# Scaled expert outputs added to token rows in memory by indexed accumulating transfers

### What is the reference?

```python
g_prob = softmax(t @ w_rg + b_rg)                 # 4 groups, top 1
g_w, g_top = top_k(g_prob, 1)
top_v, top_i = top_k(e_sel, 2)                    # 8 experts of the group, top 2
top_w = softmax(top_v) * g_w
# combine[token, group, expert] = top_w for the two chosen experts, else 0
hg = silu(einsum('nd,edf->nef', t, w_g[gi])) * einsum('nd,edf->nef', t, w_u[gi])
out = out + einsum('nef,efd->nd', hg * combine[:, gi, :, None], w_d[gi])
...
x = x + out
return rmsnorm(x, final_norm_g)
```

### What does the change do?

The token rows `x` are stored to `acc_d` in memory once the first gather has landed. The copies of the expert outputs multiply them by a weight for each slot, and one indexed transfer of GpSimd for each pair adds the rows to `acc_d`; each waits for the one before it to land. Slots without a token have an index out of bounds and are skipped. The slot weights come from 24 further small matmuls beside the eight of the spare map. At the end `x` is read back from `acc_d`. The zero fill of `y_d`, the gathers `y_g`, the additions and their row indices and ordered weights are gone.

```diff
-    y_d = nc.dram_tensor("y_d", [NCH * CH, D], f32).ap()
+    acc_d = nc.dram_tensor("acc_d", [S, D], f32).ap()
...
         def stored(eng, b, pairs):
             if pairs > 0:
-                eng.wait_ge(y_st[b], 32 * pairs)
+                eng.wait_ge(y_st[b], 16 * pairs)
...
+            for b in range(2):
+                stored(sp, b, NP // 2)
+            for i in range(NT):
+                sp.dma_start(x[:, i, :], acc_d[i * P:(i + 1) * P]).then_inc(acc_in[i], 16)
...
-            pool.wait_ge(hi_done, 4)
-            pool.dma_start(y_d[NE * CH:NCH * CH].rearrange("(a p) n -> p a n", p=P),
-                           zeros[:, :].unsqueeze(1).broadcast_to([P, OVF * CH // P, D])).then_inc(zero_st, 16)
...
+            def add_rows(p):
+                pool.wait_ge(y_act, p + 1)
+                pool.wait_ge(y_dve, p + 1)
+                stored(pool, (p + 1) % 2, (p + 1) // 2)
+                pool.indirect_dma_start(out=acc_d, out_offset=bass.IndirectOffsetOnAxis(ap=gidx[:, p:p + 1], axis=0),
+                                        in_=y_sb[:, p % 2, :], in_offset=None, bounds_check=S - 1, oob_is_err=False,
+                                        compute_op=ALU.add).then_inc(y_st[p % 2], 16)
+
+            gather(0)
+            gather(1)
+            pool.wait_ge(acc_st, 16 * NT)
+            for p in range(NP):
+                if p + 2 < NP:
+                    gather(p + 2)
+                add_rows(p)
...
-            for i in range(NT):
-                outputs(0, i, (NE - 2) * CH)
...
-            for i in range(NT):
-                outputs(1, i, NCH * CH)
             rstd_of(2)
...
             def y_out(p):
                 act.wait_ge(moe_used, PP * p + PP)
                 stored(act, p % 2, p // 2)
-                act.activation(y_sb[:, p % 2, 0:512], bank[6], ACT.Copy).then_inc(y_act, 1)
-                act.wait_ge(y_act, p + 1)
-                act.wait_ge(y_dve, p + 1)
-                for g in range(2):
-                    act.dma_start(y_d[(2 * p + g) * CH:(2 * p + g + 1) * CH], y_sb[64 * g:64 * g + CH, p % 2, :]).then_inc(y_st[p % 2], 16)
+                if p == 0:
+                    act.wait_ge(map_ok, 2)
+                act.activation(y_sb[:, p % 2, 0:512], bank[6], ACT.Copy, scale=wsl[:, p:p + 1]).then_inc(y_act, 1)
+
+            act.wait_ge(xg_in[0], 16)
+            for i in range(NT):
+                act.dma_start(acc_d[i * P:(i + 1) * P], x[:, i, :]).then_inc(acc_st, 16)
...
+            dve.tensor_tensor(wt, oh12, over(wab, oe32), ALU.mult)
+            link(dve.tensor_tensor(ohcw, ohc, over(wab, oc), ALU.mult))
...
-                dve.tensor_copy(y_sb[:, p % 2, 512:1024], bank[7]).then_inc(y_dve, 1)
+                dve.tensor_scalar(y_sb[:, p % 2, 512:1024], bank[7], wsl[:, p:p + 1], None, ALU.mult).then_inc(y_dve, 1)
...
-            for i in range(NT):
-                wait_apart(dve, dve_seen, yg_in[i], anyov * 16 + 16)
-                add_expert(0, i)
-            for i in range(NT + 2):
-                if i < NT:
-                    dve.wait_ge(yg_in[NT + i], 16)
-                    dve.wait_ge(comb, i + 1)
-                    add_expert(1, i)
-                if i >= 2:
-                    dve.wait_ge(rstd_ok, 2 * NT + i - 1)
-                    norm(2, i - 2, x[:, i - 2, :])
+            for i in range(NT):
+                dve.wait_ge(rstd_ok, 2 * NT + i + 1)
+                norm(2, i, x[:, i, :])
...
                 for n in range(2 * NT):
-                    ins = mm(bank[2][0:SL, 256:256 + OVF], oh_sl[:, n, :], ohc[:, n, :], n == 0, n == 2 * NT - 1)
+                    mm(bank[2][0:SL, 256:256 + OVF], oh_sl[:, n, :], ohc[:, n, :], n == 0, n == 2 * NT - 1)
+                for n in range(2 * NT):
+                    mm(bank[2][0:SL, 256 + OVF:256 + 2 * OVF], oh_sl[:, n, :], ohcw[:, n, :], n == 0, n == 2 * NT - 1)
+                for n in range(2 * NT):
+                    for g in range(2):
+                        ins = mm(bank[2][SL * g:SL * g + SL, 320:320 + NP], ohs[:, n, :], wt[:, n, NP * g:NP * g + NP], n == 0, n == 2 * NT - 1)
                 ins.then_inc(map_ps, 1)
```

More of the change, by code:

```diff
@@ L86, in build @@
         diag = at("diag", [8, 1024], f32, Z + 48.5)
-        zeros = at("zeros", [P, D], f32, Z + 52.5)
         biasA = at("biasA", [P, 8, 257], f32, Z + 68)
@@ L112, in build @@
         dump1 = at("dump1", [P, D], f32, Z + 20)
-        y_g = at("y_g", [P, 2, NT, D], f32, Z + 36)
         raw_pre = [at(f"raw_pre{s}", [P, 1024], f32, raw0 + 4 * s) for s in range(SPLIT)]
@@ L137, in build @@
         oht = rt2[:, 1472:1728].rearrange("p (a e) -> p a e", e=NE)
+        wt = rt2[:, 1728:1984].rearrange("p (a e) -> p a e", e=NE)
+        ohcw = rt2[:, 1216:1216 + 8 * OVF].rearrange("p (a c) -> p a c", c=OVF)
         tok = cst[:, C_TOK:C_TOK + NT]
@@ L145, in build @@
         rbias = small[:, 40:76]
-        wk = small[:, 76:84]
-        row_i = ismall[:, 0:8]
+        slots = cst[:, C_T32:C_T32 + NP + OVF + 1]
+        wsl = slots[:, 0:NP]
+        wsl_ov = slots[0:SL, NP:NP + OVF]
+        w_ov = slots[0:SL, NP + OVF:NP + OVF + 1]
         ctl = ismall[0:1, 8:8 + OVF + 4]
@@ L173, in build @@
                              "lgT_ps", "lgT_ok", "map_oh", "map_ps", "map_ok", "slot_ok")]
-        h2_ok, h2_st, zero_st, xg_zero = sem("h2_ok"), sem("h2_st"), sem("zero_st"), sem("xg_zero")
+        h2_ok, h2_st, acc_st, xg_zero = sem("h2_ok"), sem("h2_st"), sem("acc_st"), sem("xg_zero")
         xg_in = [sem(f"xg_in{r}") for r in range(2)]
@@ L181, in build @@
                              "ov_hT", "ov_y", "ov_ya", "ov_yd", "ov_st")]
-        yg_in = [sem(f"yg_in{n}") for n in range(8)]
-        comb, out_ok, out_st = sem("comb"), sem("out_ok"), sem("out_st")
+        acc_in = [sem(f"acc_in{n}") for n in range(NT)]
+        out_ok, out_st = sem("out_ok"), sem("out_st")
         pe_seen, pool_seen, sp_seen, act_seen, dve_seen = sem("pe_seen"), sem("pool_seen"), sem("sp_seen"), sem("act_seen"), sem("dve_seen")
@@ L361, in _ @@
                         sp.dma_start(raw[k][:, :], moe_w[bass.ds(e, 1), k].rearrange("a p n -> p (a n)")).then_inc(ov_w, 16)
+                    wait_apart(sp, sp_seen, ov_st, v * 16 + 16)
+            for b in range(2):
+                stored(sp, b, NP // 2)
+            for i in range(NT):
+                sp.dma_start(x[:, i, :], acc_d[i * P:(i + 1) * P]).then_inc(acc_in[i], 16)
             for i in range(NT):
@@ L380, in _ @@
             pool.wait_ge(one_ok, 1)
-            link(pool.memset(zeros[:, :], 0.0))
             def rstd_of(n):
@@ L426, in _, with gather @@
             pool.wait_ge(xg_zero, 1)
-            for p in range(NP):
+            def gather(p):
                 if p >= 2:
@@ L432, in _ @@
                                         bounds_check=S - 1, oob_is_err=False).then_inc(xg_in[p % 2], 16)
[L434 to L438, removed]
+            def add_rows(p):
[12 more added lines that the diff above has]
+                add_rows(p)
             pool.wait_ge(route_ok, 1)
-            stored(pool, 0, NP // 2)
-            stored(pool, 1, NP // 2 - 1)
-            for i in range(NT):
-                outputs(0, i, (NE - 2) * CH)
             pool.wait_ge(map_ok, 2)
             nov = pool.value_load(ctl[0:1, OVF:OVF + 1], min_val=0, max_val=OVF - 1)
-            stored(pool, 1, NP // 2)
-            pool.wait_ge(moe_used, MOE)
-            pool.wait_ge(zero_st, 16)
             with pool.If(nov > 0):
+                for b in range(2):
+                    stored(pool, b, NP // 2)
+                pool.wait_ge(moe_used, MOE)
                 with pool.Fori(0, nov) as v:
@@ L454, in _ @@
                     pool.tensor_copy(gidx_ov, map_ov[:, bass.ds(v, 1)]).then_inc(ov_gi, 1)
-                    wait_apart(pool, pool_seen, ov_gi, v + 1)
+                    pool.tensor_copy(w_ov, wsl_ov[:, bass.ds(v, 1)]).then_inc(ov_gi, 1)
+                    wait_apart(pool, pool_seen, ov_gi, v * 2 + 2)
                     pool.indirect_dma_start(out=xg[0:SL, 0, :], out_offset=None, in_=h2_d,
@@ L458, in _ @@
                                             bounds_check=S - 1, oob_is_err=False).then_inc(ov_x, 16)
-                    wait_apart(pool, pool_seen, ov_st, v * 16 + 16)
-                for i in range(NT):
-                    wait_apart(pool, pool_seen, yg_in[i], 16)
-                    outputs(0, i, NCH * CH)
-            for i in range(NT):
-                outputs(1, i, NCH * CH)
+                    wait_apart(pool, pool_seen, ov_ya, v + 1)
+                    wait_apart(pool, pool_seen, ov_yd, v + 1)
+                    pool.indirect_dma_start(out=acc_d, out_offset=bass.IndirectOffsetOnAxis(ap=gidx_ov, axis=0),
+                                            in_=y_sb[0:SL, 0, :], in_offset=None, bounds_check=S - 1, oob_is_err=False,
+                                            compute_op=ALU.add).then_inc(ov_st, 16)
+                    wait_apart(pool, pool_seen, ov_st, v * 16 + 16)
             rstd_of(2)
```

(38 more changed lines are left out.)

### What did one profiled run look like?

How to read it: one execution, slowest core, us unless ns; L and a number is a source line. 1 busy time by engine, 2 the same in 40 slices (tenths; PEclk the granted TensorE clock), 3 DMA queues, 4 the chain that set the end, 5 groups by cost and what they waited for, 6 DMA issues and landing times.

```text
span 664.1 us, 7954 instructions
## 1 busy us (share of the span) xinstructions
PE 573.5 (86%) x2912; PEld 365.8 (55%) x2912; DVE 227.8 (34%) x520; ACT 199.7 (30%) x392; POOL 52.5 (8%) x71
## 2 busy tenths in 40 slices
PE   5999999999899999998899957999999977777730
PEld 3778888777576688787788853433333322222200
DVE  4313222445765623363625454111111111111146
ACT  6314322546655626512222430211111111111102
POOL 3300000000000000000000011100010000000045
PEclk9999999999999999998999966999999999999985
DMA  7696233100300342223499396999999999999965
GB/s 280 190 418 227 90 114 101 65 1 0 128 1 1 113 162 106 79 96 126 150 406 363 128 393 215 411 410 409 412 409 410 410 411 410 411 410 411 394 210 221
DMA packets 47332, 161.12 MB, mean 243 GB/s; under 512 B 6545, under 2 KB 7729, under 8 KB 47298
## 3 DMA queue, kind: packets, MB, share of 16 engines
q1 hardware_dynamic: 39506, 137.07, 54.1%
q0 software_dynamic: 5168, 15.21, 6.3%
q10 hardware_dynamic: 2624, 8.39, 3.2%
HBM read 149.61 MB, written 15.24 MB: 248 GB/s over the span
## 4 chain that ended last, share of the span: by engine, by line
PE 72%; DMA 14%; DVE 6%; ACT 3%; issue 2%; POOL 1%; SPq 1%; ACTq 0%; POOLq 0%; DVEq 0%
PE bank L1031 55%; DMA raw<-moe_w 12%; PE wide L1031 11%; PE bank L1143 2%; PE bank L1046 2%; DVE w_lo L690 1%; DMA y_g<-y_d,ismall 1%; DVE hidT L985 1%; PE bank L1299 1%; SPq L351 1%; DVE hid L978 1%; DVE hid L980 1%; ACT sg L639 1%; DMA xg<-h_d,ismall 1%; ACT hT_hi L494 0%
## 5 line engine op out<-in xcount | busy, mean ns | idle before, releaser
L1031 PE MATMUL bank<-raw,xT 128*64 128x512 f32 x512 | 119.1, 606 | 20.5 <-DMA raw<-moe_w 19.3
L690 DVE TENSOR_TENSOR w_lo<-raw_pre,w_hi 128x1024 fp32r<-128x1024 f32 x48 | 58.3, 1224 | 147.8 <-ACT w_hi L484 147.7
L1031 PE MATMUL bank<-w_hi,hT_hi 128*128 128x512 f32 x224 | 90.4, 403 | 2.5 <-issue 1.3
L1031 PEld LDWEIGHTS bank<-raw,xT 128*64 128x64 f32 x512 | 35.6, 139 | 101.0 <-issue 64.2
L484 ACT ACTIVATE w_hi<-raw_pre 128x1024 fp32r<-128x1024 f32 x50 | 52.4, 1058 | 127.8 <-PE bank L1031 93.8
L1031 PE MATMUL bank<-w_lo,hT_hi 128*128 128x512 f32 x224 | 87.9, 392 | 0.0
L1031 PE MATMUL bank<-w_hi,hT_lo 128*128 128x512 f32 x224 | 87.6, 391 | 0.0
L1031 PE MATMUL wide<-raw,hidT 128*64 128x512 f32 x256 | 58.5, 599 | 8.3 <-DVE hidT L985 8.3
L978 DVE TENSOR_TENSOR hid<-bank,sg 128x256 f32<-128x256 f32 x16 | 6.8, 425 | 131.4 <-ACT sg L639 131.4
L1031 PEld LDWEIGHTS bank<-w_hi,hT_hi 128*128 128x128 f32 x224 | 42.3, 189 | 14.2 <-issue 5.7
L1031 PEld LDWEIGHTS bank<-w_hi,hT_lo 128*128 128x128 f32 x224 | 42.3, 189 | 9.2
(11 more groups left out here) (195 smaller groups left out, 710.6 us busy)
## 6 DMA issues: line engine op xcount, KB each, us to landing
raw<-moe_w SPq DMA_DIRECT2D x192, 512.0 KB, 15.6
raw_pre<-pre_w SPq DMA_DIRECT2D x50, 512.0 KB, 3.3
y_d<-y_sb ACTq DMA_DIRECT2D x32, 192.0 KB, 5.8
y_d<-zeros POOLq DMA_DIRECT2D x1, 4608.0 KB, 27.3
x<-x_in SPq DMA_DIRECT2D x4, 512.0 KB, 5.4
biasB<-diag_d SPq DMA_DIRECT2D x1, 2048.0 KB, 25.1
x<-x_in POOLq DMA_DIRECT2D x2, 1024.0 KB, 7.6
h_d<-h ACTq DMA_DIRECT2D x4, 512.0 KB, 8.1
```

What stands on the lines that cost most here:

```text
L690: dve.tensor_tensor(w_lo[s][:, :], raw_pre[s][:, :], w_hi[s][:, :].bitcast(f32), ALU.subtract).then_inc(lo_done, 1)
L1031: return pe.matmul(dst, lhsT, rhs, start=first, stop=last)
```

### How long did it take before?

| | |
|---|---|
| median of 3 runs | 666.01 us (665.39 to 668.94) |
| profiled execution | 665.92 us, span 664.1 us |
| busy: TensorE, VectorE, ScalarE, GpSimd | 573.5, 227.8, 199.7, 52.5 us |
| chain that ended last | PE 72%, DMA 14%, DVE 6%, ACT 3% |
| DMA, in the span | 161.12 MB, mean 243 GB/s |
| `y_d<-y_sb` stores | 32, of 192 KB, 5.8 us to landing |
| `xg` gathers | 16, 7.2 us to landing |
| `y_g` gathers | 8, 5.9 us to landing |

### What did the forecast say?

The prediction took the transfers, as total work of the 16 DMA engines, to bound the expert stage. From 666.0 us it added 0.5 for added rows and 2 for slot maps, less 6 at the end: 662.5 us, range 655 to 675.

### What happened to the run time?

Slower: a run takes 1.9% more time than it did.

The changed kernel takes 678.52 us (median of 5 runs, 677.83 to 681.36) against 666.54 us for the kernel before on the same chip: a ratio of 1.0191, 95% interval 1.0167 to 1.0216. The change makes the kernel about 12 us slower. The profiled execution took 680.59 us, span 678.8 us.

A forecast was written before the change was run, and what follows sets the result against it.

The forecast's parts named there:

- What bounds the stage: Expert stage from about 400 us: the work of the 16 DMA engines sets when the last weights land, 630.2 us before.
- An added row at one and a half copies, +0.5 us net: Expert stage: accumulating transfers cost 15.4 us, against about 14.9 us of removed output stores before the last weights land.
- the prediction's own account: Expert stage: if an added row costs two copies, 20.6 us for fifteen pairs, the kernel takes 667.7 us.
- The strongest way to slower, three copies, 678 us: Expert stage: an added row costs two reads and a write in sequence, 30.9 us instead of 15.4; slower overall had 0.27.
- The copy of the token rows mostly free: Storing the token rows, 2 MB, falls mostly into a stretch where the queues wait for free slots.
- +2 us for the small products of the slot maps: Before the first pair: 24 further small products delay its start by about 2 us, as sixteen such took 1.92 us.
- The end 6 us shorter: After the last product: add and plain read-back replace store, four gathers and eight additions; last normalisation begins near 653.5, -6 us.

### Why the prediction missed

The prediction was 662.5 us, faster, with a range to 675; the kernel took 678.5 us. The main cause of the measured outcome is the added row: it costs a DMA engine two copies' work, and the rows lie unevenly over the engines, in a stage whose length is the time of the most loaded engines. With plain writes in place of the adds the kernel took 663.2 us, 15.4 us less; with all rows still added but spread evenly over the partitions 668.5 us, 10.0 us less; with both 658.7 us. So, on the way from 658.7 to 678.5, the second copy costs 9.8 us with even rows, the placement costs 4.4 us with plain writes (663.15 - 658.72), and the two together 5.6 us more than their sum; that a badly placed row is also twice as long would explain this. With the rows crowded further, and all of them added, it took 692.1 us.

- *What bounds the stage.* Right: the transfers. The last wait for weights ended 15.5 us later (645.74 for 630.24 us), and that is the whole loss. (The prediction called 630.2 us the landing of the last weights; it is the end of TensorE's last wait for them, and by the landing times the last piece came at 635.2 us, and at 650.8 in the changed kernel.) The length of the stage was read as a sum of work over 16 engines, though, from a mean share of 1.03. The step that failed is this one: the mean does not show which engine the weights wait for. In the last six microseconds before that wait ended the mean share was 0.96 in the kernel before, 0.86 with the rows added and evenly spread, 0.42 in the changed kernel and 0.20 with the rows crowded, for the same number of added rows in the last three.
- *An added row at one and a half copies, +0.5 us net, since no row priced it.* Too low: it costs two. The indexed queue's work fell from 40.0 to 27.7 us when the same rows were written instead of added, 2.9 us per MB on top of 2.6. By the prediction's own account that gives 667.7 us, still 11 us short: some 5 us of that is the end (below), and the other 6 us fall to the placement by subtraction.
- *The strongest way to slower, three copies, 678 us.* The number came out and the reason did not: two copies and crowding.
- *The copy of the token rows mostly free.* Right, as far as it was run: leaving it out beside plain writes changed 663.15 to 663.01 us.
- *+2 us for the small products of the slot maps.* The size was right and the place was not. The products of the slot maps took 2.92 us for 1.06, so 1.9 us more, and they lie inside the first pair, behind its gate and up products. The pair itself began 2.1 us later (407.88 for 405.77) for other reasons: 0.8 us lie before the gather's index, a part that moved by up to 3 us between executions of kernels that share it; 0.4 us are the gather (3.86 us for 3.42), and 0.9 us the four issues of the copy of the token rows on ScalarE. Moving these to another queue took the 0.9 us away and left the time at 680.0 us. What the products themselves add to the time was not isolated.
- *The end 6 us shorter.* Only 0.8 us. From the last products to the last normalisation it did shrink, from 21.6 to 19.0 us (638.22 to 659.77; 655.42 to 674.42), but the add took 5.9 us to land, where 4.3 had been guessed and a plain write took 3.2, and the four read-backs took 8.4 us from first issue to last landing (663.00 to 671.40). And the last products took 5.38 us instead of 3.68, with a granted clock of 0.66 and then 0.50 in that stretch (0.50 is the lower of the two levels, 1.2 GHz) for 1.00 before. In the 8 us ahead of it TensorE had been busy for 4.1 us, waiting for weights and then for the SwiGLU.

Which engine moved which row the profile does not show: its records do not name engines. The Trainium skill ("DMA: Bandwidth & Descriptors", section "The descriptor swizzle") says of a transfer to 128 partitions that four neighbouring partitions go to one engine and that partition p and p + 32 of a half share one. The even and the crowded order were laid out by that rule, and both runs agree with it: 10.0 us less and 13.6 us more than the order of the change, with the sixteen parts of an add 0.5 to 1.4 us (one in 3.9) and 2.5 to 6.3 us apart for 1.4 to 4.3. The added rows are read from on-chip memory and the gathered ones written to it. Whether an engine's own work or its way to on-chip memory is the limit was not told apart.

### What carries over to other kernels?

Where a stage is bound by transfers, price a transfer by what it asks of the most loaded engine, not by its bytes over sixteen: an indexed transfer that skips rows is as uneven as its valid rows are. An accumulating transfer saves gathers and additions at the end and pays with a second copy's time on the DMA engines; in a stage that the transfers bound this cost 9.8 us, so try it where these have slack (no run here did). Dealing the valid rows evenly over groups of four partitions cost twelve small vector operations here and was worth 10 us when rows were added, 4.4 us when they were written. Even so the change only drew level with the kernel before: 668.5 us, ratio 1.0026 (1.0001 to 1.0052). The gathers of the kernel before skip the same rows; whether the even order would make that kernel faster was not run.

### What did the runs show of the hardware?

- A row of 4 KB added in memory: 0.327 us of an engine for 0.16 us when written.
- Issuing an accumulating indexed transfer holds GpSimd for 1.59 us, a plain one of the same rows for 1.00 us. The page's groups of the changed kernel and of the one with plain writes:

```profile
L441 POOL DMA_INDIRECT acc_d<-y_sb,ismall x16 | 25.4, 1588 | 201.9 <-DVE y_sb L985 191.6
```

```profile
L441 POOL DMA_INDIRECT acc_d<-y_sb,ismall x16 | 16.1, 1005 | 197.5 <-DVE y_sb L984 186.6
```

- Placement alone, with equal packets, bytes and additions, moved the kernel from 668.5 to 692.1 us, and the transfers' rate in the middle of the stage from about 395 to 343 GB/s. In the even order these stretches were

```profile
475.00:500.00 25.00, 23.21 (x116) 8.57 (x114) 3.92 (x8) 4.18 (x8) 5.23 (x4) 1.00 1.03 395
500.00:525.00 25.00, 23.21 (x116) 8.66 (x114) 4.04 (x8) 4.31 (x8) 5.23 (x4) 1.00 1.03 396
```
